# First head's projections and the first pair's rotation placed between the gates' projections

## The diff under test

Before, all four gates are projected first, then the rotated queries of the first pair are made and split into parts, then the first head's queries, keys and values are projected. Now the order is: gate 0; the first head's queries, keys and values; gate 1; the projection of the rotated columns and the start of their copies; gate 2; the rotation; gate 3; the split and the moves of the rotated queries. The fence after the gates becomes one without TensorE behind gate 0, with an explicit wait of TensorE for the normalized vectors, and a second such fence stands behind gate 3. The weights are laid out in the new order.

```diff
-    tiles += [(f"og{h}", 8, 128) for h in range(4)]
+    tiles += [("og0", 8, 128)]
     for h in range(4):
+        tiles += [(f"qn{h}", 2, 128), (f"kn{h}", 1, 128), (f"vn{h}", 1, 128)]
         if h == 0:
-            tiles += [("qp0", 2, 128)]
-        tiles += [(f"qn{h}", 2, 128), (f"kn{h}", 1, 128), (f"vn{h}", 1, 128)]
+            tiles += [("og1", 8, 128), ("qp0", 2, 128), ("og2", 8, 128), ("og3", 8, 128)]
...
             p.add("ready", on="act", after=turned_done + kv_done)
-            for h in range(1, 4):
-                linear(f"og{h}", h_rhs, CH1, gate_evac(gts[h]))
-            p.fence()
+            p.fence(False)
...
-            for _ in rotated_steps(0, None, turned_t[0]):
-                pass
-            rotated_parts(0, turned_t[0])
+            p.add("ready", on="pe", after=kv_done + [t for x in q_t.values() for t in x])
             for _ in parts_steps(0, None):
                 pass
+            linear("og1", h_rhs, CH1, gate_evac(gts[1]))
+            turning = rotated_steps(0, None, turned_t[0])
+            for _ in range(3):
+                next(turning)
+            linear("og2", h_rhs, CH1, gate_evac(gts[2]))
+            finish(turning)
+            linear("og3", h_rhs, CH1, gate_evac(gts[3]))
+            p.fence(False)
+            rotated_parts(0, turned_t[0])
             p.fence()
             at.run(units, [])
```

## The program it belongs to

```python
cq, ckv, kr, qd, kd, vd, g = _split(h @ w_in, ODD_SPLITS)      # ranks 256, 128, 64; ...; g is the gate
q  = (rmsnorm(cq, q_norm_g) @ w_qb).reshape(B, T, 4, 128 + 64)
kv = (rmsnorm(ckv, kv_norm_g) @ w_kvb).reshape(B, T, 4, 128 + 128)
q_nope, q_pe = q[..., :128], q[..., 128:]
k_nope, v    = kv[..., :128], kv[..., 128:]
q_pe, k_pe = _rope(q_pe, cos, sin), _rope(kr[:, :, None, :], cos, sin)
q = concatenate([q_nope, q_pe]);  k = concatenate([k_nope, broadcast(k_pe)])
ym = softmax(q @ k.T * 192 ** -0.5) @ v                         # over 1024 + 256 keys
y  = concatenate([ym, yd]) * silu(g)
x  = x + gate * (y @ w_out)
```

## Baseline

| | before |
|---|---|
| median of 3 runs | 3783.07 us (3779.55 to 3783.47) |
| profiled execution | 3786.55 us, span 3784.4 us |
| TensorE matmuls busy | 3455.7 us, 91% |
| VectorE busy | 2124.7 us, 56% |
| ScalarE busy | 1411.4 us, 37% |
| GpSimd busy | 297.7 us, 8% |

### Its profile

The page is one execution under the profiler, slowest core; times in us unless marked ns, Lnnn a source line. Parts: engine busy times, 40 slices in busy tenths (PEclk is TensorE's granted clock), DMA queues, the critical chain, the costliest instruction groups (busy, mean ns, idle before and its releaser), DMA issues. The chain is left out here.

```text
span 3784.4 us, 43717 instructions
## 1 busy us (share of the span) xinstructions
PE 3455.7 (91%) x17694; PEld 2679.9 (71%) x17694; DVE 2124.7 (56%) x3918; ACT 1411.4 (37%) x2581; POOL 297.7 (8%) x431
## 2 busy tenths in 40 slices
PE   6999988897998999999899988888799999988888
PEld 4677766565877888887765677777677666676677
DVE  5799953444757666665556554455354444334444
ACT  3322264444233222322333244444324555434441
POOL 1122210001111000000000000000001000000000
PEclk9799999998999999999999998998799999989999
DMA  3333320002522222332210100010211101010112
GB/s 123 117 123 134 139 91 17 30 23 100 189 92 73 77 82 84 111 131 81 84 31 25 49 23 30 23 36 33 102 64 62 33 33 33 23 35 7 35 54 85
DMA packets 76632, 257.16 MB, mean 68 GB/s; under 512 B 9928, under 2 KB 11976, under 8 KB 76432
## 3 DMA queue, kind: packets, MB, share of 16 engines
q1 hardware_dynamic: 42192, 132.68, 10.5%
q0 software_dynamic: 30784, 109.12, 8.3%
q10 hardware_dynamic: 3456, 12.58, 0.8%
HBM read 193.53 MB, written 50.32 MB: 64 GB/s over the span
## 5 line engine op out<-in xcount | busy, mean ns | idle before, releaser
L2940 PE MATMUL PS<-m,m 128*128 128x512 f32 (+3 forms) x3476 | 1395.5, 403 | 84.2 <-DVE m L3297 16.8
L2942 PE MATMUL PS<-m,m 128*128 128x512 f32 (+3 forms) x3476 | 1338.3, 386 | 0.0
L2941 PE MATMUL PS<-m,m 128*128 128x512 f32 (+3 forms) x3476 | 1337.1, 386 | 0.0
L2940 PEld LDWEIGHTS PS<-m,m 128*128 128x128 f32 (+2 forms) x3476 | 664.3, 192 | 318.9 <-issue 77.0
L2942 PEld LDWEIGHTS PS<-m,m 128*128 128x128 f32 (+2 forms) x3476 | 664.1, 192 | 133.7 <-issue 0.8
L2941 PEld LDWEIGHTS PS<-m,m 128*128 128x128 f32 (+2 forms) x3476 | 667.7, 193 | 119.7 <-issue 1.5
L3229 ACT COPY m<-PS 128x512 f32<-128x512 f32 x352 | 205.1, 588 | 455.2 <-PE PS L3056 454.6
L3066 PE MATMUL PS<-m,m 128*64 128x256 f32 (+1 forms) x1408 | 307.8, 410 | 28.7 <-ACT m L3229 21.6
L3300 DVE TENSOR_TENSOR m<-m,m 128x512 fp32r<-128x512 f32 (+3 forms) x303 | 233.6, 790 | 163.0 <-ACT m L3141 161.9
L3141 ACT CAST m<-m 128x512 fp32r<-128x512 f32 (+3 forms) x303 | 198.7, 690 | 327.7 <-DVE m L3514 182.8
L3047 PE MATMUL PS<-m,m 64*128 64x256 f32 (+5 forms) x1968 | 248.0, 362 | 45.3 <-ACT m L3218 25.7
(11 more groups left out here) (204 smaller groups left out, 3198.8 us busy)
## 6 DMA issues: line engine op xcount, KB each, us to landing
m<-in_w SPq DMA_DIRECT2D x222, 512.0 KB, 3.8
g_scratch<-m ACTq DMA_DIRECT2D x24, 512.0 KB, 2.6
m<-g_scratch POOLq DMA_DIRECT2D x24, 512.0 KB, 4.8
u_scratch<-m POOLq DMA_DIRECT2D x40, 256.0 KB, 3.2
m<-u_scratch POOLq DMA_DIRECT2D x20, 512.0 KB, 4.2
m<-in_w SPq DMA_DIRECT2D x40, 256.0 KB, 4.0
x_scratch<-m POOLq DMA_DIRECT2D x2, 4096.0 KB, 13.4
m<-m POOLq DMA_DIRECT2D x60, 128.0 KB, 2.7
```

What stands on the lines that cost most here:

```text
L2940: pe.e.engine.matmul(o, L[0], X[0], start=start, stop=False)
L2941: pe.e.engine.matmul(o, L[0], X[1], start=False, stop=False)
L2942: return pe.e.engine.matmul(o, L[1], X[0], start=False, stop=stop)
```

## Timing with the edit

The edit hardly moved the run time (+0.18%).

The changed kernel takes 3788.64 us (median of 14 runs) against 3782.31 us before (14 runs). The ratio is 1.0018, with a 95% interval of 1.0011 to 1.0025: about 6 to 7 us are lost (4 to 9 by the interval), and nothing is gained. One of the 14 executions, of 8387.11 us, was in a slow state; the ratio leaves it out, and the median of the other 13 is 3788.52 us. Busy times hardly move: TensorE 3451.9 us (3455.7 before), VectorE 2124.5, ScalarE 1412.5. The span of the profiled execution is 3788.4 us (3784.4).

A forecast was written before the change was run, and what follows sets the result against it. TensorE was taken to set the pace to the end. Removed 13.3 us, added about 18 to 20, so 5 to 6 us worse: 3788.5 us predicted, between 3781.5 and 3794.5.

The forecast's parts named there:

- What is removed: First pair's rotation, hidden under the third and fourth gates: removes about 12.6 us, plus 0.7 us of the old fence.
- The first new hole: After the first gate, TensorE waits for all normalized vectors: 4.4 us idle, then about 3.1 us at the low clock.
- The second new hole: Behind the fourth gate, silu, high part, low part and four moves of the rotated queries run uncovered: 9.2 us.
- The cold start of the attention: After the uncovered moves, the attention starts cold: 1.5 to 3 us more.
- None of it hidden: TensorE sets the pace to the end as well, so the 5 to 6 us worse count in full.
- no change: Whole kernel: a loss under 0.2%, called no measurable change, leaning slower; within 0.2% had chance 0.60, slower 0.34.

## Looking back

### Why the prediction was right

The main cause of the outcome: the change hides the rotation of the first pair, which is worth 11.4 us by itself (with that part alone the kernel took 3770.84 us against 3782.26), but it also takes the first head's queries, keys and values out of the place where they covered the moves of the rotated queries, and puts them where their own input is not ready. That opens two holes on TensorE, 9.93 and 4.58 us long, with a stretch at half of TensorE's clock behind each, which cost some 18 us together (3788.64 against 3770.84 us). The balance is the 6 to 7 us that were measured. Forecast were 3788.5 us, from 5 to 6 us of loss.

The mechanism was right, and each term came out within about 1 us of its forecast. That the totals agree to 0.14 us is in part luck: the forecast set out from 3783.07 us, the median of three runs, and 14 runs gave 3782.31. From the traces, 14.1 us are gone (9.47 of the old stop, 3.12 of low clock, 0.69 of a fence, and 0.80 for which the first scores waited for ScalarE) and 19.5 are new (4.58 and 3.04 for the first hole, 9.93 and 1.39 for the second, 0.53 for a small wait); the balance is 5.4 us, and the stage up to the first softmax measures 5.6 more.

- *What is removed.* The forecast was that a stop of 9.47 us goes, with 3.1 us of low clock behind it and 0.7 us of a fence. In the trace after none of these is left, and the gates run for 35.2 us without a hole. With the hiding alone the gain was 11.4 us and not 13.3: there the first scores still wait 1.77 us for the moves, where they waited 0.80 for ScalarE before, and the first head's keys wait 0.39 us for their weights' low part; that is 1.4 of the 1.9 us. The stop had come from ScalarE's order: the weights of the keys stood behind the split of the rotated queries, which waited for copies and six VectorE steps. The Trainium skill, page "PSUM — Partial Sum Buffer", section "Engine vs sequencer instructions", calls the queues of ScalarE, VectorE and GpSimd strictly first in, first out. The trace agrees: ScalarE sat idle for 9.09 us ahead of that split, with the weights listed behind it.
- *The first new hole.* Forecast were 4.4 us of waiting for the normalized vectors and 3.1 us of low clock. Measured were 4.58 us idle; then 30 matmuls, worth 27 of 512 columns or 6.2 us at 0.231 us each, took 9.3 us, so 3.0 us more. With the second gate put ahead of the first head's projections the kernel took 3779.49 us, 9.2 less; its stage was 7.5 us shorter, which is the sum that was forecast.
- *The second new hole.* Forecast were 9.2 us for the silu of the last gate, the high and the low part of the rotated queries and their four moves. Measured were 9.93: the steps took 0.60, 1.04 and 1.23 us as read, the first move was issued 0.6 us after the low part instead of 0.3, and the score matmuls began 6.40 us after that instead of 6.2. With the first head's projections put back behind the moves, and the first hole kept, the hole was 1.67 us and the kernel took 3779.11 us, 9.5 less.
- *The cold start of the attention.* Forecast were 1.5 to 3 us. The first 36 score matmuls took 7.06 us instead of 5.67, 1.4 us more, just under the range. The next 36 took 7.86 instead of 7.21, but that is not to be put down to the hole: they took 7.62 and 7.77 in the two kernels where the projections cover the moves.
- *None of it hidden.* It was argued that TensorE sets the pace here, so that holes count in full. The stage is 5.6 us longer up to the first softmax, close to the 6.3 us between the medians, and closing either hole takes nearly the same off the stage whether the other is open or not (7.5 and 7.1 us for the first, 9.9 and 9.5 for the second).
- *What was missed.* The transposes of the values wait 1.23 us instead of 0.70, since the value copies now stand behind the weights of the second gate on ScalarE. It is 0.5 us and was in no term. The loss came out a little above the 5 to 6 us that were summed, and 0.2%, the bound below which it was called no change, lies inside the interval (1.0011 to 1.0025): that the change is slower is shown, on which side of 0.2% it lies is not.

### What to carry to other kernels

A piece of work that is moved to fill one hole leaves the place that it filled before: ask what it was covering there and whether its own inputs are ready where it goes. Here filler (the gates) and chain (the rotation) were in the right places, and the first head's projections were best left where they were, beside the moves that nothing else in this kernel covered. Where two changes come in one edit, closing one effect at a time, and both, shows in three runs which half to keep: here the hiding of the rotation, without the earlier projections.

### What the runs showed of the hardware

The time at the low clock does not follow the length of the idle time ahead of it. The stretches from TensorE's restart on (length, busy us of the engines, then the granted clock), first the kernel before, then the changed kernel behind its first and its second hole, then the kernel with the second gate put ahead:

```profile
3390.71:3396.88 6.17, 6.17 (x17) 5.01 (x18) 3.39 (x7) 2.44 (x6) 2.07 (x4) 0.50 0.94 205
...
3344.21:3350.20 5.99, 5.99 (x14) 4.75 (x15) 0.98 (x2) 1.26 (x4) 0.00 (x0) 0.50 0.27 88
...
3401.79:3404.80 3.01, 3.01 (x9) 2.53 (x10) 0.00 (x0) 0.30 (x1) 0.00 (x0) 0.50 0.00 0
...
3391.39:3395.39 4.00, 4.00 (x11) 3.32 (x12) 0.00 (x0) 0.30 (x1) 0.00 (x0) 0.50 0.00 0
```

After 9.47 us of idling the kernel before ran 6.2 us at a granted clock of 0.50; after 4.58 us the changed kernel ran 6.0 us so, but after 9.93 us only 3.0, and after 9.83 us the kernel with the second gate ahead 4.0. After idle times of 1.67 and 1.77 us the clock was 1.00 from the first score matmul on. What was lost is about half of the stretch each time: the projections lost 3.1 us in 6.2 and 3.0 in 6.0, the 36 score matmuls 1.4 us in 3.0 (7.06 us instead of 5.67) and 1.8 in 4.0 (7.51). The granted clock reads 0.50 and 1.00, which are the levels of 1.2 and 2.4 GHz; the matmuls of 512 columns start 0.43 and 0.23 us apart there. The Trainium skill, page "TensorE: Matmul & The Clock Gate", section "What's actually happening", says that a gate passes half or all of the clock's pulses by how busy the array has been of late; the rows agree with the two levels and with the fall after idling.

The four moves of 256 KB within the on-chip memory held TensorE for 6.40 us from their first issue, of which the issues take 2.07. Where projections ran beside them, and the loads of their weights, it was 7.19 and 7.30 us from the first issue to the first score matmul, with a median landing of 5.0 and 4.7 us instead of 4.1; that the loads are the cause is not shown.
